# Stick-breaking attention in steps of 256 keys, two neighbouring keys in one partition

### What does this kernel compute?

```python
for blk in range(S // Q_BLOCK):
    t0 = blk * Q_BLOCK
    L = t0 + Q_BLOCK
    z = jnp.einsum('bhqd,bhkd->bhqk', q[:, :, t0:L], k[:, :, :L])
    t_idx = t0 + jnp.arange(Q_BLOCK)
    s_idx = jnp.arange(L)
    mask = s_idx[None, :] < t_idx[:, None]
    log_keep = jnp.where(mask, jax.nn.log_sigmoid(-z), 0.0)
    later = lax.cumsum(log_keep, axis=3, reverse=True) - log_keep
    w = jnp.where(mask, jnp.exp(jax.nn.log_sigmoid(z) + later), 0.0)
    outs.append(jnp.einsum('bhqk,bhkd->bhqd', w, v[:, :, :L]))
...
x = x + g * y            # y = attention @ w_o
```

### Which lines change?

A step now covers 256 keys: keys 2r and 2r+1 of a block lie in partition r of two tiles, a and b, by a permuted copy of k and strided weights for v. With ea and eb for the two keys, VectorE makes t = (1 + ea) * eb, which is the pair's share for the second tile, and u = min(t, TOP) + ea, so that log(1 + u) = log(1 + ea) + log(1 + eb) takes one log, one suffix sum and one exp for both keys; w = min(e, TOP) * E is one pass over both halves, of 2048 columns in a full step. There are 160 steps: 128 over 512 columns and 32 over 256. Masks are added to z by matmuls with a constant of 1e30. The q, k, v and attention-output copies go to ScalarE, E_sb, u_sb and w_sb have one buffer each, side jobs share one PSUM bank, the output projection runs in two rounds over four row blocks instead of four over two, and the weights of q and k, and of v, each have half of the third weight slot during attention. The diff, cut to the steps and the order of the engines, without the lines that it removes (they stand in the kernel above):

```diff
+    large = (j == s).astype(np.float32) * LARGE
...
 def first_col(qc, kb):
+    return max(0, 256 * (kb - 2 * qc))
+PERIODS = [(hg, hp) for hg in range(4) for hp in range(2)]
+STEPS = [(hg, hp, qc, kb) for hg, hp in PERIODS for qc in range(NT) for kb in range(2 * qc + 1, -1, -1)]
 FIRST = {}
 for _i, (_hg, _hp, _qc, _kb) in enumerate(STEPS):
     FIRST.setdefault((_hg, _hp, _qc), _i)
+LAST = {(hg, hp, qc): FIRST[hg, hp, qc] + 2 * qc + 1 for hg, hp, qc in FIRST}
...
+        if kind in ("xb", "gate"):
+            places = {kind: (kind,)}
+        elif kind == "qk":
+            places = {"qk": ("2a",)}
+        elif kind == "v":
+            places = {"v": ("2b",)}
+        elif inside or (kind == "down" and unit[1:5] == (0, 0, 1, 2)):
+            places = {0: ("0",), 1: ("1",)}
+        else:
+            places = {0: ("0",), 1: ("1",), 2: ("2a", "2b")}
...
+    qT, kT, vv0, vv1, oT, et0, et1, sp0, sp1, w_sb = scratch(
+        ("qT", [128, NT, 512], BF16), ("kT", [128, 2, S], BF16), ("vv0", [128, NB, 256], BF16), ("vv1", [128, NB, 256], BF16),
+        ("oT", [128, 4, S], BF16), ("e_sb0", [128, 2, 2, 512], F32), ("e_sb1", [128, 2, 2, 512], F32),
+        ("sp_sb0", [128, 2, 512], BF16), ("sp_sb1", [128, 2, 512], BF16), ("w_sb", [128, 2, 2, 512], BF16))
+    et2 = gelu[:, :, :].rearrange("p a (b c) -> p a b c", c=512)
+    vv, et, sp_sb = [vv0, vv1], [et0, et1, et2], [sp0, sp1]
+    E_sb, u_sb = nrm[:, 0:2, :], nrm[:, 2:4, :]
...
             def z_mm(i):
                 hg, hp, qc, kb = STEPS[i]
                 c = first_col(qc, kb)
+                diagonal = kb >= 2 * qc
+                for job in (("q", hg, hp, qc), ("k", hg, hp, kb // 2)):
+                    q.wait_ge(sig[out_event(job)[0]], job)
+                for ab in range(2):
+                    if i > 0:
+                        q.wait_ge(sig["e_set"], (i - 1, ab))
+                    for s in range(2):
+                        pr = slice(64 * s, 64 * s + 64)
+                        ins = mm(banks[2 * ab + s][:, c:512], kT[pr, hp, kb * 256 + ab * 128:kb * 256 + ab * 128 + 128],
+                                 qT[pr, qc, c:512], True, True)
+                    if not diagonal:
+                        ins.then_inc(sig["z_mm"].sem, sig["z_mm"].mark((i, ab)))
+                if not diagonal:
+                    return
+                for ab in range(2):
+                    for s in range(2):
+                        if ab == 0:
+                            mm(banks[s][:, c:c + 1], large, negUI[:, 0:1], False, True, skip=True)
+                            ins = mm(banks[s][:, c + 1:c + 255].rearrange("p (a b) -> p a b", b=2), large,
+                                     negUI[:, 1:128].unsqueeze(2).broadcast_to([128, 127, 2]), False, True, skip=True)
+                        else:
+                            ins = mm(banks[2 + s][:, c:c + 256].rearrange("p (a b) -> p a b", b=2), large,
+                                     negUI[:, :].unsqueeze(2).broadcast_to([128, 128, 2]), False, True, skip=True)
+                    ins.then_inc(sig["z_mm"].sem, sig["z_mm"].mark((i, ab)))
             def r_mm(i, m, part):
                 hg, hp, qc, kb = STEPS[i]
                 c = first_col(qc, kb)
                 for s in range(2):
+                    ins = mm(banks[4 + s][:, c:512], m, sp_sb[i % 2][:, s, c:512], False, True, skip=True)
                 ins.then_inc(sig["r_mm"].sem, sig["r_mm"].mark((i, part)))
...
+                for ab in range(2):
+                    for s in range(2):
+                        ins = mm(banks[6][64 * s:64 * s + 64, c:512],
+                                 vv[hg % 2][:, 2 * kb + ab, hp * 128 + s * 64:hp * 128 + s * 64 + 64],
+                                 w_sb[:, ab, s, c:512], False, True, skip=True)
...
             for i in range(last + 1):
                 q.wait_ge(sig["sp_set"], i)
                 r_mm(i, negUI, "local")
+                side(i, "early")
+                if i + 2 <= last:
+                    z_mm(i + 2)
                 if i > 0:
                     o_mm(i - 1)
+                side(i, "late")
                 q.wait_ge(sig["E_set"], i)
                 if i != LAST[STEPS[i][:3]]:
                     r_mm(i, negLs, "rest")
                 elif i < last:
                     r_zero()
             o_mm(last)
...
+            def e_op(i, ab):
                 c = first_col(*STEPS[i][2:])
+                q.wait_ge(sig["z_mm"], (i, ab))
                 if i >= 3:
                     q.wait_ge(sig["w_set"], i - 3)
+                elif i == 2:
+                    q.wait_ge(sig["norm_mm"], (0, 1, NT - 1))
+                act(et[i % 3][:, ab, :, c:512], pairs[ab][:, :, c:512], AF.Exp, "e_set", (i, ab), scale=0.125)
             def sp_op(i):
+                c = first_col(*STEPS[i][2:])
+                q.wait_ge(sig["u_set"], i)
                 if i >= 2:
                     q.wait_ge(sig["r_mm"], (i - 2, "local" if i - 2 == LAST[STEPS[i - 2][:3]] else "rest"))
+                act(sp_sb[i % 2][:, :, c:512], u_sb[:, :, c:512], AF.Ln, "sp_set", i, bias=1.0, scale=1.0)
             def E_op(i):
                 c = first_col(*STEPS[i][2:])
                 q.wait_ge(sig["r_mm"], (i, "local"))
+                if i >= 1:
+                    q.wait_ge(sig["w_set"], i - 1)
+                act(E_sb[:, :, c:512], pairs[2][:, :, c:512], AF.Exp, "E_set", i)
...
+            e_op(0, 0)
+            e_op(0, 1)
+            e_op(1, 0)
             sp_op(0)
+            e_op(1, 1)
+            for i in range(n):
+                if i > 0:
+                    side(i - 1, "late")
+                if i > 1 and i - 2 == LAST[STEPS[i - 2][:3]]:
+                    o_out(i - 2)
                 E_op(i)
+                side(i, "early")
+                if i + 2 < n:
+                    e_op(i + 2, 0)
+                if i + 1 < n:
                     sp_op(i + 1)
+                if i + 2 < n:
+                    e_op(i + 2, 1)
+            side(n - 1, "late")
+            o_out(n - 1)
...
+            def t_op(i):
+                c = first_col(*STEPS[i][2:])
+                e = et[i % 3]
+                q.wait_ge(sig["e_set"], (i, 1))
+                done(h.scalar_tensor_tensor(out=e[:, 1, :, c:512], in0=e[:, 0, :, c:512], scalar=1.0, in1=e[:, 1, :, c:512],
+                                            op0=ALU.add, op1=ALU.mult), "t_set", i)
...
+            def u_op(i):
+                c = first_col(*STEPS[i][2:])
+                e = et[i % 3]
+                q.wait_ge(sig["t_set"], i)
+                if i > 0:
+                    q.wait_ge(sig["sp_set"], i - 1)
+                else:
+                    q.wait_ge(sig["h_set"], (0, 1, NT - 1))
+                done(h.scalar_tensor_tensor(out=u_sb[:, :, c:512], in0=e[:, 1, :, c:512], scalar=TOP, in1=e[:, 0, :, c:512],
+                                            op0=ALU.min, op1=ALU.add), "u_set", i)
             def w_op(i):
+                c = first_col(*STEPS[i][2:])
+                e = et[i % 3]
                 q.wait_ge(sig["E_set"], i)
+                q.wait_ge(sig["t_set"], i)
+                if i >= 1:
+                    q.wait_ge(sig["o_mm"], i - 1)
+                if c == 0:
+                    done(h.scalar_tensor_tensor(out=w_sb[:, :, :, :].rearrange("p a b c -> p a (b c)"),
+                                                in0=e[:, :, :, :].rearrange("p a b c -> p a (b c)"), scalar=TOP,
+                                                in1=E_sb.rearrange("p b c -> p (b c)").unsqueeze(1).broadcast_to([128, 2, 1024]),
+                                                op0=ALU.min, op1=ALU.mult), "w_set", i)
+                else:
+                    h.scalar_tensor_tensor(out=w_sb[:, 0, :, c:512], in0=e[:, 0, :, c:512], scalar=TOP, in1=E_sb[:, :, c:512],
+                                           op0=ALU.min, op1=ALU.mult)
+                    done(h.scalar_tensor_tensor(out=w_sb[:, 1, :, c:512], in0=e[:, 1, :, c:512], scalar=TOP, in1=E_sb[:, :, c:512],
+                                                op0=ALU.min, op1=ALU.mult), "w_set", i)
...
+            t_op(0)
+            u_op(0)
+            t_op(1)
+            side(0, "early")
+            u_op(1)
+            side(0, "late")
+            for i in range(n):
                 w_op(i)
+                if i + 2 < n:
+                    t_op(i + 2)
+                if i + 1 < n:
+                    side(i + 1, "early")
+                if i + 2 < n:
+                    u_op(i + 2)
+                if i + 1 < n:
+                    side(i + 1, "late")
```

More of the change, by code:

```diff
@@ L263 @@
     FIRST.setdefault((_hg, _hp, _qc), _i)
-LAST = {(hg, hp, qc): FIRST[hg, hp, qc] + 4 * qc + 3 for hg, hp, qc in FIRST}
+LAST = {(hg, hp, qc): FIRST[hg, hp, qc] + 2 * qc + 1 for hg, hp, qc in FIRST}
+PROLOGUE = [job for t in range(2) for job in (("q", 0, 0, t), ("k", 0, 0, t), ("v", 0, 2 * t), ("v", 0, 2 * t + 1))]
+PROLOGUE += [("sum", 0, 1, NT - 1)]
```

(131 more changed lines are left out.)

296 lines of the change are left out of this document (134 added, 162 removed).

### What does the profiler show before the change?

One profiled execution on the slowest core, in us unless ns is written; L12 is line 12 of the kernel. 1 busy time (PEld: TensorE's weight loads), 2 busy tenths in 40 slices (PEclk: granted clock), 3 DMA queues, 4 the chain that ended last, 5 costly groups with the idle time before them and its releaser, 6 DMA issues.

```text
span 3264.3 us, 42815 instructions; the slowest of 8 cores (3227.4 to 3264.3 us)
## 1 busy us (share of the span) xinstructions
PE 2951.7 (90%) x14455; PEld 1282.2 (39%) x14736; DVE 1492.8 (46%) x2000; ACT 1599.8 (49%) x1967; POOL 271.9 (8%) x317
## 2 busy tenths in 40 slices
PE   2999999898888888887999999999998999999997
PEld 1444444333333333222444444444443444444443
DVE  1312322555665755666323323323556555565323
ACT  3310411598899897898312213213665455654112
POOL 1100111000000000000011011111010001001110
PEclk8988999899999999998999999999999999999999
DMA  9775566133233233122455556575455546445763
GB/s 197 85 96 71 65 84 91 20 46 46 40 46 46 40 46 46 27 33 27 65 78 71 69 75 80 69 98 71 65 69 67 67 57 75 62 65 62 126 78 84
DMA packets 324800, 220.79 MB, mean 68 GB/s; under 512 B 24176, under 2 KB 314352, under 8 KB 324592
## 3 DMA queue, kind: packets, MB, share of 16 engines
q0 software_dynamic: 315920, 201.05, 47.1%
q1 hardware_dynamic: 8672, 16.99, 1.6%
HBM read 410.66 MB, written 8.39 MB: 128 GB/s over the span
## 4 chain that ended last, share of the span: by engine, by line
PE 74%; ACT 10%; issue 6%; DVE 5%; DMA 4%; DVEq 0%; POOL 0%; ACTq 0%; POOLq 0%
PE bank L581 74%; ACT sp_sb L814 3%; DMA wslot<-ffn_w_gu 2%; DVE w_sb L1185 1%; DVE nrm L1028 1%; ACT hT L814 1%; ACT E_sb L814 1%; ACT gelu L814 1%; ACT e_sb L814 1%; DMA wslot<-sb_w_qkv 1%; ACT L814 1%; DVE xT L1033 1%; DMA wslot<-mod_w 1%; ACT sg L814 1%; DVE e_sb L1174 0%
## 5 line engine op out<-in xcount | busy, mean ns | idle before, releaser
L581 PE MATMUL bank<-hT,wslot 128*128 128x512 bf16 x6016 | 1380.7, 385 | 45.7 <-DMA wslot<-ffn_w_gu 19.0
L581 PEld LDWEIGHTS bank<-hT,wslot 128*128 128x128 bf16 x6144 | 598.4, 99 | 784.7 <-issue 143.9
L814 ACT ACTIVATE sg<-bank 128x512 f32<-128x512 f32 x352 | 208.4, 595 | 1046.4 <-PE bank L581 1044.6
L1131 DVE TENSOR_TENSOR actT<-bank,sg 128x512 bf16<-128x512 f32 x352 | 242.5, 690 | 912.6 <-PE bank L581 649.6
L581 PE MATMUL bank<-actT,wslot 128*128 128x512 bf16 x2755 | 624.2, 384 | 4.3 <-ACT ra L814 0.9
L1033 DVE SCALAR_TENSOR_TENSOR xT<-bank,gsc,xT 128x512 f32<-128x512 f32 x576 | 423.5, 748 | 357.4 <-PE bank L581 353.6
L1185 DVE TENSOR_TENSOR w_sb<-e_sb,E_sb 128x1024 bf16<-128x1024 f32 (+2 forms) x320 | 340.5, 1064 | 279.4 <-ACT E_sb L814 276.2
L581 PEld LDWEIGHTS bank<-actT,wslot 128*128 128x128 bf16 x2816 | 278.0, 99 | 341.7 <-issue 35.8
L581 PE MATMUL bank<-sp_sb,cbf 128*128 128x512 bf16 (+3 forms) x1178 | 310.4, 350 | 62.0 <-ACT sp_sb L814 34.1
L814 ACT ACTIVATE E_sb<-bank 128x1024 f32<-128x1024 f32 (+2 forms) x320 | 286.2, 895 | 78.7 <-PE bank L581 77.0
L814 ACT ACTIVATE sp_sb<-e_sb 128x1024 bf16<-128x1024 f32 (+2 forms) x320 | 295.2, 922 | 20.6 <-DVE e_sb L1174 18.5
(11 more groups left out here) (70 smaller groups left out, 1459.6 us busy)
## 6 DMA issues: line engine op xcount, KB each, us to landing
wslot<-ffn_w_gu POOLq DMA_DIRECT2D x176, 512.0 KB, 9.1
wslot<-mod_w POOLq DMA_DIRECT2D x36, 1024.0 KB, 9.9
wslot<-ffn_w_down POOLq DMA_DIRECT2D x32, 1024.0 KB, 10.5
wslot<-ffn_w_down POOLq DMA_DIRECT2D x16, 768.0 KB, 9.1
xT<-x SPq DMA_DIRECT2D x4, 2048.0 KB, 18.6
out<-onT SPq DMA_DIRECT2D x8, 1024.0 KB, 4.6
wxb<-lru_w_in POOLq DMA_DIRECT2D x10, 512.0 KB, 7.4
wgate<-lru_w_in POOLq DMA_DIRECT2D x10, 512.0 KB, 8.2
```

The source lines that it names most:

```text
L581: return h.matmul(out, lhsT=lhsT, rhs=rhs, start=first, stop=final, skip_group_check=skip)
L814: h.activation(out=out, in_=in_, func=func, **kw).then_inc(sig[name].sem, sig[name].mark(key))
L1131: done(h.tensor_tensor(out=actT[:, 2 * pu + cc, cols(t)], in0=banks[2 + n % 2][:], in1=sgs[n % 2][:], op=ALU.mult), "act_set", (*run, n))
```

### What were the times without the change?

| what | value |
|---|---|
| device time, median of 3 runs | 3239.63 us (3237.84 to 3244.02) |
| span of the profiled execution, its slowest core | 3264.3 us (cores 3227.4 to 3264.3) |
| busy in the span: TensorE, VectorE, ScalarE | 2951.7, 1492.8, 1599.8 us |
| mean granted TensorE clock of that core | 0.963 |
| stretch in which E_sb is written or read | from between 620 and 630 to between 1510 and 1520 us: about 890 us |
| chain that ended last, by engine | PE 74%, ACT 10%, issue 6%, DVE 5%, DMA 4% |

### What was predicted before the run?

ScalarE was taken to come nearest to setting the attention pace before, VectorE after: 765 us of work plus 72 us of waits and a few for the start, near 840 us, 50 less, so 3190 us, range 3115 to 3255.

### What happened to the run time?

Change in run time: -1.3%.

The changed kernel takes 3201.56 us (median) where the kernel before takes 3240.01 us. The ratio is 0.9874, with a 95% interval of 0.9860 to 0.9888, or 41 us less (36 to 45). This ratio and all others here leave out executions in which the cores of one die ran at a markedly lower granted clock, as one of the four of the changed kernel did (3543.11 us, clock 0.81 to 0.82 on one die).

A forecast was written before the change was run, and what follows sets the result against it.

The forecast's parts named there:

- ScalarE gets off the path, with some 670 us of work, and no longer binds: Attention steps: ScalarE makes four passes where two old full steps made six, about 670 us with the copies it takes over.
- VectorE takes over with 765 us of work: Attention steps: 128 full at 4.9 us and 32 half at 3.0 make 723 us; with 56 residual updates 765 us.
- Waits of 0.45 us a step, 72 us in all: Attention steps: allowance for engines waiting on each other, added to VectorE's work over the 160 steps.
- The floor falls by some 125 us: Attention steps: from about 890 us before to VectorE's 765 us after, of which not all was expected to arrive.
- The causes of these waits: single buffers, one bank, one half slot for the query-key weights: Attention steps: single E_sb, u_sb, w_sb; side bank's copy in ScalarE's queue; weight load can hold TensorE; 72 us allowed.
- A few us more for a longer start: Start of attention: a few us added to the 72 us of waits, giving attention near 840 us.
- 50 us less in all: Attention: near 840 us after the change against about 890 us before, for a kernel time of 3190 us.

### Why was the prediction right, and where it wasn't?

The forecast of 3190 us stood on one main reason, that ScalarE set the pace of the attention steps and that VectorE would take over at a lower total; 3201.56 us were measured, 3240.01 before the change. **The main cause of the gain is that ScalarE set the pace of the attention steps before and now makes four passes over 1024 columns where it made six: its busy time in the steps fell from 791.6 to 625.4 us, and the steps from 891.9 to 846.8 us, with VectorE now the busiest engine at 716.1 us.** In the kernel before, taking half of ScalarE's log away gave 1.6%, and taking a quarter of the step's matmuls from TensorE gave 0.1%, nothing within its interval. So the suffix-sum matmuls that the change saves would have gained nothing by themselves. Whether the change would gain as much without that saving isn't shown, nor what the masks that left VectorE and the two output rounds that fell away are worth.

- *ScalarE gets off the path, with some 670 us of work, and no longer binds.* In part. Its work is 625 us, less than forecast, but it still counts: with the log of the changed kernel made for one head only, the kernel got 20 us faster and the steps 27 us shorter; VectorE then stood idle for 107 us instead of 131, about half of that because t waited less for the exps.
- *VectorE takes over with 765 us of work.* Right in kind, and too high: 716 us. The 1024-column passes take 1.22 us, not the 1.283 us of an instruction of the same form in the recurrent layer, the 512-column ones 0.69 instead of 0.744 us, and the 2048-column one 2.29 instead of 2.35; that is some 30 us. The sum of durations also counts overlaps twice: VectorE's rows in the steps add up to about 741 us, the window counts 716. VectorE isn't a bound by itself, though: with its u pass made for one head only, its work fell by 74 us and the time by 37.
- *Waits of 0.45 us a step, 72 us in all.* Too low: VectorE stands idle for 131 us. This is the term that was mis-sized, and by chance it cancels the one above: 765 + 72 with a few for the start made 840 us for the steps, and 846.8 were measured. For ordinary full steps the allowance was near (0.54 us from one w pass to the next); what it lacked is the half step, over 256 columns, that opens each block of queries: the stretches from one full-width w pass to the next that hold such a step have 2.2 us of idle time each, 70 us in all.
- *The floor falls by some 125 us.* This set the whole time of the steps before, 890 us with its waits, against VectorE's work alone after. Work against work, the busiest engine's fell by 75.5 us (791.6 to 716.1), and its idle time rose from 100 to 131 us; the difference is the 45 us that the steps gained.
- *The causes of these waits: single buffers, one bank, one half slot for the query-key weights.* In part. The largest wait is that of w for TensorE, 55 us, because the one buffer of w is read by a product with v that stands behind z, masks and projections in TensorE's queue. Without the mask matmuls it fell to 40 us and the time by 15 us. With the copies of q, k, v and the output given back to VectorE it falls to 11 us, but the kernel is 24 us slower. The weights' half slot held TensorE for only 10.3 us in two waits (10.8 in five in 800 us of the kernel before), but w waited 14.4 of its 55 us right behind these two, while TensorE worked off what they had held up. A wait that the forecast didn't have is that of u for t, its own predecessor on VectorE, 22 us.
- *A few us more for a longer start.* Not seen. The first q·k matmul comes at 593 to 595 us in the kernel after and its variants, and at 596 to 598 us in the two variants of the kernel before, though one block of 512 tokens more is projected ahead of it; among the cores of one execution of the changed kernel it varies more, from 584 to 597 us. In the profile before, TensorE waits 3.2 and 4.7 us there for a copy of q by VectorE; there is no such wait after.
- *50 us less in all.* 41 were timed, 36 to 45 by the interval. The profiles give 45 in the steps; the last output projection, which now sums over four row blocks, runs from the end of the last product with v for 9.4 instead of 6.7 us, which leaves 42.

The step that failed is thus the size of the waits, 72 us where 131 were measured. That the forecast of the time held is luck in this: the work on the other side of the sum was overestimated by nearly as much. What the single buffer of w alone costs isn't shown: a second one was not tried.

### What carries over to other kernels?

Where three engines pass one step around, find the one that the others wait for, and test it by cutting one of its passes in half: in the kernel before half a log was worth 40 to 50 us and a quarter of the matmuls nothing, though both engines were busy for over 85% of the time. Cut a pass on the next engine too: in the changed kernel half of what was taken came off the steps whether it was taken from VectorE or from ScalarE, so neither was the only limit. After work is moved to another engine, the sum of its passes is a floor, here 716 us under 847; compare it with the old engine's work and not with the old time, and look for the new waits where the pattern of steps breaks, here at the half steps. And price an instruction that doesn't exist yet by the nearest row of the same operands: over 1024 columns the form with a scalar read from memory took 1.283 us, the one with an immediate 1.22, 5% less.

### What did the runs show of the hardware?

The end of one VectorE instruction and the start of the next are not the same when the second reads what the first wrote. In the DVE timeline of the kernel after (start, duration, instruction, idle time ahead of it):

```profile
946.67 2.29 DVE L1309 SCALAR_TENSOR_TENSOR w_sb<-e_sb,nrm 128x2048 bf16<-128x2048 f32 x1 [0.91 <-PE bank L611]
948.88 1.22 DVE L1285 SCALAR_TENSOR_TENSOR e_sb<-e_sb 128x1024 f32<-128x1024 f32 x1
950.27 1.23 DVE L1297 SCALAR_TENSOR_TENSOR nrm<-e_sb 128x1024 f32<-128x1024 f32 x1 [0.17 <-DVE e_sb L1285]
...
954.83 1.22 DVE L1285 SCALAR_TENSOR_TENSOR e_sb<-e_sb 128x1024 f32<-128x1024 f32 x1
955.97 0.75 DVE L1138 SCALAR_TENSOR_TENSOR xT<-bank,gsc,xT 128x512 f32<-128x512 f32 x1
956.63 1.22 DVE L1297 SCALAR_TENSOR_TENSOR nrm<-e_sb 128x1024 f32<-128x1024 f32 x1
```

The t pass after w starts 0.08 us before the recorded end of w (946.67 + 2.29 = 948.96); the u pass, which reads t, starts 0.17 us after the end of t. So a dependent pair, where the second waits for the first one's semaphore, costs about a quarter of a microsecond more than an independent one. VectorE's waits in the changed kernel count 127 such cases between 600 and 1420 us, 22 us in all. Where a residual update stands between t and u, as in the last three rows, the gap isn't there.

When TensorE had a quarter of its step matmuls taken away in the kernel before, its granted clock in the steps went down from 0.96 to 0.89 and its busy time only from 764 to 721 us, where the columns taken away come to about 115 us at the full clock (an estimate: two matmuls at 0.22 us in each of 224 full steps, less in the 96 others). Why the clock fell isn't shown.

After TensorE had stood for 4.55 us for late weights in the changed kernel, its granted clock was 0.50 from 704.3 to 709.0 us, the level of 1.2 GHz; it had been 1.00, the level of 2.4 GHz, between 690 and 699 us. Four matmuls over 512 columns took 1.87 us at 704.28 us and 1.04 us at 711.23 us. VectorE's wait of 6.80 us for the product behind these matmuls lies wholly after the weights had landed.
